# Sixteen experts on one core: gate, up and down by three products of high and low parts, with the way down moved behind the next expert's gate and up

**Profiler page.** How to read it: one execution, slowest core, us unless ns; L and a number is a source line. 1 busy time by engine, 2 the same in 40 slices (tenths; PEclk the granted TensorE clock), 3 DMA queues, 4 the chain that set the end, 5 groups by cost and what they waited for, 6 DMA issues and landing times.

```text
span 2863.9 us, 30233 instructions
## 1 busy us (share of the span) xinstructions
PE 2580.2 (90%) x11744; PEld 1956.3 (68%) x11744; DVE 1157.0 (40%) x1664; ACT 801.4 (28%) x1110; POOL 161.5 (6%) x165
## 2 busy tenths in 40 slices
PE   5899886899999489999997999978999999799996
PEld 3674464677777258666875888856866787588885
DVE  5635564000000431354346655333135434655533
ACT  3432313010000142233233433313223323433331
POOL 0001100000000100331000000000033100000000
PEclk8995596899999789899998999989989999899998
DMA  6535041688888413101221222221210122122221
GB/s 238 191 117 206 1 179 50 254 317 319 316 313 311 185 54 117 41 7 59 89 103 45 102 97 95 103 75 67 103 48 1 70 93 88 59 94 98 103 89 45
DMA packets 55809, 353.75 MB, mean 124 GB/s; under 512 B 6016, under 2 KB 6656, under 8 KB 19328
## 3 DMA queue, kind: packets, MB, share of 16 engines
q1 hardware_dynamic: 40464, 294.67, 27.8%
q10 hardware_dynamic: 8640, 30.08, 2.8%
q0 software_dynamic: 6576, 27.26, 2.4%
HBM read 319.49 MB, written 32.51 MB: 123 GB/s over the span
## 4 chain that ended last, share of the span: by engine, by line
PE 44%; issue 40%; DVE 4%; POOL 2%; ACT 2%; DMA 1%; POOLq 0%; DVEq 0%; ACTq 0%
PE lin L870 9%; PE lin L629 7%; PE lin L630 6%; PE lin L643 5%; PE lin L882 5%; PE attn L729 3%; PE score L704 2%; PE trans L715 2%; PE lin L634 2%; POOL y L1861 1%; DVE rstd L1375 1%; PE sums L674 1%; PE sums L669 1%; PE score L701 1%; PE lin L807 0%
## 5 line engine op out<-in xcount | busy, mean ns | idle before, releaser
L629 PE MATMUL lin<-h_r,ring_r 128*128 128x512 f32 x1584 | 626.7, 396 | 46.5 <-ACT h_r L1053 35.7
L630 PE MATMUL lin<-h_r,ring_r 128*128 128x512 f32 x1584 | 622.0, 393 | 0.0
L1505 DVE TENSOR_TENSOR ring_r<-ring,ring_r 128x2048 fp32r<-128x2048 f32 x138 | 316.2, 2292 | 559.1 <-ACT ring_r L1049 559.0
L629 PEld LDWEIGHTS lin<-h_r,ring_r 128*128 128x128 f32 x1584 | 301.0, 190 | 123.7 <-ACT h_r L1053 31.0
L643 PE MATMUL lin<-low_r,ring_r 128*128 128x512 f32 x1392 | 350.1, 391 | 1.9
L630 PEld LDWEIGHTS lin<-h_r,ring_r 128*128 128x128 f32 x1584 | 301.4, 190 | 62.0
L1049 ACT CAST ring_r<-ring 128x2048 fp32r<-128x2048 f32 x138 | 262.4, 1902 | 166.1 <-PE lin L634 105.5
L643 PEld LDWEIGHTS lin<-low_r,ring_r 128*128 128x128 f32 x1392 | 261.3, 188 | 63.2 <-DVE low_r L1511 9.8
L870 PEld LDWEIGHTS lin<-y,ring 128*128 128x128 f32 x2304 | 262.6, 194 | 11.0 <-issue 11.0
L870 PE MATMUL lin<-y,ring 128*128 128x128 f32 x2304 | 263.0, 277 | 2.1 <-DVE y L1741 1.1
L1327 ACT ACTIVATE ob<-lin,lvec 128x512 f32<-128x512 f32 x88 | 68.7, 781 | 301.6 <-PE lin L643 243.7
(11 more groups left out here) (287 smaller groups left out, 3151.5 us busy)
## 6 DMA issues: line engine op xcount, KB each, us to landing
ring<-in_weights SPq DMA_DIRECT2D x281, 1024.0 KB, 4.9
slots_in<-nab POOLq DMA_DIRECT2D x1, 13312.0 KB, 42.6
y<-slots_in ACTq DMA_DIRECT2D x20, 512.0 KB, 3.6
slots_out<-ob ACTq DMA_DIRECT2D x18, 512.0 KB, 8.7
nab<-in_na_bias ACTq DMA_DIRECT2D x12, 448.0 KB, 3.3
slots_out<-nab POOLq DMA_DIRECT2D x1, 3072.0 KB, 48.4
x<-in_xT ACTq DMA_DIRECT2D x1, 2048.0 KB, 10.9
outT<-x POOLq DMA_DIRECT2D x1, 2048.0 KB, 6.6
```

What stands on the lines that cost most here:

```text
L629: pe.matmul(acc, wh, high(k), start=(k == 0), stop=False)
L630: mm = pe.matmul(acc, wl, high(k), start=False, stop=False)
L1505: dve.tensor_tensor(ring_r[:, slot, :], ring[:, slot, :], whole(ring_r[:, HIGH_SLOT[ph.name][c], :]), ALU.subtract).then_inc(*w_low.on(ph, c))
```

**Starting point.**

| what | value |
|---|---|
| time of the three runs | 2856.5, 2861.3, 2867.2 us (median 2861.3) |
| the profiled execution | span 2863.9 us; no time of its own is given beside the span |
| mean granted clock of TensorE | 0.924 |
| PE, PEld busy | 2580.2 us (90%), 1956.3 us (68%) |
| DVE, ACT, POOL busy | 1157.0 us (40%), 801.4 us (28%), 161.5 us (6%) |
| DMA | 353.75 MB, mean 124 GB/s |
| chain that ended last | PE 44%, issue 40%, DVE 4% |

**Task.**

```python
def hierarchical_moe(u, w_grp, b_grp, w_exp, b_exp, w_e_gate, w_e_up, w_e_down):
    ...
    comb = jnp.sum(jax.nn.one_hot(expert_id, N_EXPERTS, dtype=jnp.float32)
                   * top_w[..., None], axis=1).astype(t.dtype)
    y = jnp.zeros_like(t)
    for e in range(N_EXPERTS):
        h = jax.nn.silu(t @ w_e_gate[e]) * (t @ w_e_up[e])
        y = y + comb[:, e:e + 1] * (h @ w_e_down[e])
    return y.reshape(b, s, d)
```

**Modification.**

- Gate and up now keep the rows stationary and move the weights in 512 columns. Each expert's gate, up and down are computed by three products of parts: 8 x 3, 8 x 3 and 8 x 3 products for a tile. The weight stream for gate and up changes its layout to the moving one.
- Each chunk is split: ACT copies the high part into `tile_high` (in `big` and `low`, free at that time), DVE subtracts it in place in the ring. The turned rows and the hidden values are split in the same way.
- The hidden values now have the tokens on the partitions, so four more transposes turn them (`turn_hidden`).
- Stage M is straight code. In it TensorE goes gate(e), transposes of the rows of e+1, transposes of the hidden values of e-1, up(e), down(e-1). The stream's order becomes gate, up of e, then down of e-1. The transposes use PSUM banks of their own (`score`, `trans`), and down uses `attn`.
- `xt` becomes two buffers, `sil` and `hid` one each. Stage O has its own order and loads all six slots from a stream of 12 chunks a trip. A small table of the router moves from `big` to `low`, and `slots_in` has one tile more.

```diff
...
-M_TRIPS = EXPERTS // TILES_PER_TRIP
-TRIPS = {"A": 1, "M": M_TRIPS, "O": 0, "B": 1, "L": LAYERS}
+TRIPS = {"A": 1, "M": 1, "O": 0, "B": 1, "L": LAYERS}
...
+M_CHUNKS = [("g", 0, i) for i in range(2)] + [("u", 0, i) for i in range(2)] + [
+    x for e in range(1, EXPERTS) for x in
+    [(n, e - (n == "d"), i) for n in PARTS for i in range(2)]] + [("d", EXPERTS - 1, i) for i in range(2)]
+O_CHUNKS = [(n, u, i) for n, u in (("g", 0), ("u", 0), ("g", 1), ("u", 1), ("d", 0), ("d", 1)) for i in range(2)]
...
@@ SP
+            for c in range(RING, len(M_CHUNKS)):
+                sp.wait_ge(*tile_used(M, M_CHUNKS[c - RING]))
+                load(c % RING, tile_chunk(M_CHUNKS[c]))
...
@@ PE
+            def gate_or_up(ph, n, e):
+
+                name = ph.name
+                full, bank = ((gate_full, 0), (up_full, 1))[n == "u"]
+                for i in range(2):
+                    wh, wl = tile_parts(ph, (n, e, i))
+                    for q in range(4):
+                        k = 4 * i + q
+                        kh, kl = (b[e % 2][:, k // 4, (k % 4) * P:(k % 4 + 1) * P] for b in (xg_high, xg_low))
+                        pe.matmul(lin[:, bank, :], kh, wh[:, q * S:(q + 1) * S], start=(k == 0), stop=False)
+                        pe.matmul(lin[:, bank, :], kh, wl[:, q * S:(q + 1) * S], start=False, stop=False)
+                        mm = pe.matmul(lin[:, bank, :], kl, wh[:, q * S:(q + 1) * S], start=False, stop=(k == KB - 1))
+                    mm.then_inc(*(first_used[name].on(ph, (n, e, 0)) if i == 0 else full[name].on(ph, e)))
...
+            turn_rows(M, 0, (xt_in[0], 16))
...
+            for e in range(EXPERTS):
+                pe.wait_ge(*xg_ready["M"].by(M, (e, 1)))
+                if e >= 1:
+                    pe.wait_ge(*sil_ready["M"].by(M, e - 1))
+                gate_or_up(M, "g", e)
+                turn_rows(M, e + 1, (xt_in[(e + 1) % 2], 16 * ((e + 1) // 2 + 1)))
+                if e >= 1:
+                    turn_hidden(M, e - 1)
+                gate_or_up(M, "u", e)
+                if e >= 1:
+                    if e >= 2:
+                        pe.wait_ge(*yt_ready["M"].by(M, (e - 2, 1)))
+                    down(M, e - 1)
+            turn_hidden(M, EXPERTS - 1)
+            pe.wait_ge(*yt_ready["M"].by(M, (EXPERTS - 2, 1)))
+            down(M, EXPERTS - 1)
...
             with pe.Fori(0, n_trips) as j:
                 ph = Phase("O", j)
                 for e in range(2):
-                    expert_tile(ph, e, (xt_in, j * 32 + 16 * (EXPERTS + e + 2)))
+                    if e == 1:
+                        pe.wait_ge(*xg_ready["O"].by(ph, (1, 1)))
+                        pe.wait_ge(*sil_ready["O"].by(ph, 0))
+                    gate_or_up(ph, "g", e)
+                    if e == 0:
+                        turn_rows(ph, 1, (xt_in[1], j * 16 + 16 * (EXPERTS // 2 + 1)))
+                    else:
+                        turn_hidden(ph, 0)
+                    gate_or_up(ph, "u", e)
+                down(ph, 0)
+                turn_hidden(ph, 1)
+                turn_rows(ph, 2, (xt_in[0], j * 16 + 16 * (EXPERTS // 2 + 2)))
+                pe.wait_ge(*yt_ready["O"].by(ph, (0, 1)))
+                down(ph, 1)
...
@@ ACT
+            for t in range(2):
+                act.dma_start(xt[t], slots_in[t * P:(t + 1) * P, :]).then_inc(xt_in[t], 16)
+            split_tile(M, chunk_pair("g", 0) + chunk_pair("u", 0))
+            turned(M, 0)
+            act.dma_start(xt[0], slots_in[2 * P:3 * P, :]).then_inc(xt_in[0], 16)
+            split_tile(M, chunk_pair("g", 1))
+            for e in range(EXPERTS):
+                if e >= 1:
+                    act.wait_ge(*hid_ready["M"].by(M, e - 1))
+                silu(M, e)
+                turned(M, e + 1)
+                act.dma_start(xt[(e + 1) % 2], slots_in[(e + 3) * P:(e + 4) * P, :]).then_inc(xt_in[(e + 1) % 2], 16)
+                if e >= 1:
+                    hidden(M, e - 1)
+                    split_tile(M, chunk_pair("d", e - 1))
+                    if e + 1 < EXPERTS:
+                        split_tile(M, chunk_pair("g", e + 1))
+                    if e >= 2:
+                        act.wait_ge(yt_out, 16 * (e - 1))
+                if e + 1 < EXPERTS:
+                    split_tile(M, chunk_pair("u", e + 1))
+                if e >= 1:
+                    rows_store(M, e - 1, e - 1)
+            hidden(M, EXPERTS - 1)
+            split_tile(M, chunk_pair("d", EXPERTS - 1))
+            store(M, EXPERTS - 1, EXPERTS - 1, 16 * (EXPERTS - 1))
...
+                split_tile(ph, O_CHUNKS[0:4])
+                silu(ph, 0)
+                turned(ph, 1)
+                rows_load(1, j * 2 + (EXPERTS + 3))
+                split_tile(ph, O_CHUNKS[4:8])
+                act.wait_ge(*hid_ready["O"].by(ph, 0))
+                silu(ph, 1)
+                hidden(ph, 0)
+                split_tile(ph, O_CHUNKS[8:10])
+                store(ph, 0, j * 2 + EXPERTS, j * 32 + 16 * EXPERTS)
+                hidden(ph, 1)
+                split_tile(ph, O_CHUNKS[10:12])
+                turned(ph, 2)
...
@@ DVE
+            for e in range(EXPERTS):
+                turned(M, e + 1)
+                if e >= 1:
+                    hidden(M, e - 1)
+                    split_tile(M, chunk_pair("d", e - 1))
+                    if e + 1 < EXPERTS:
+                        split_tile(M, chunk_pair("g", e + 1))
+                gated(M, e)
+                if e + 1 < EXPERTS:
+                    split_tile(M, chunk_pair("u", e + 1))
...
```

333 lines of the change are left out of this document (194 added, 139 removed).

**Effect.** The edit saved 2.3% of the run time.

The changed kernel takes **2796.7 us** (median of four runs, 2794.4 to 2798.2), the kernel before, beside it, 2863.4 (four runs, 2856.5 to 2867.2). The ratio is 0.977, 95% interval 0.975 to 0.979. The forecast was 2804, range 2788 to 2832. The profiled execution took 2796.16 us and has a span of 2794.2, against 2863.9 before: 69.7 us less, where 57.0 were forecast.

What follows compares the result with a forecast made beforehand. TensorE's own instruction time was taken to bound the expert tiles; a later first gate, tile 0, fourteen tiles at 18.4 and the drain end the experts 57.0 us earlier, 2806.9, less 2.6 to the median: 2804 us, range 2788 to 2832.

Steps and rivals of the forecast that it cites:

- TensorE after: Expert tile on TensorE: 72 products of 512 columns, 16.32 us, plus twelve transposes, 1.80, give 18.1 us, also the floor.
- Order: Within a tile of M: subtracted down, gate and up chunks ready 0.1, 0.9 and 2.8 us before TensorE wants them.
- At nothing: Zero block, router table, register loads, later stages and loop M as straight code priced at 0; straight code at most 15 us.
- The handoff: Rival in M: a late chunk holds ScalarE's queue and TensorE, 1 us a tile, T = 19.4, total 2818; chance 0.17.
- the slot loop: Rival in M: refilling one ring slot sets the tile from a 15.4 us landing; at 17.8, total 2892; chance 0.05.
- The transfers as a bound: Rival in M: DMA at 363 GB/s sets the tile, T = 20.2, 25 us more, total 2829; chance 0.12.
- first scatter to first gate: Start of the experts: casts and subtractions put the first gate at 522.0 instead of 514.9, 7.1 us later.
- tile 0: First expert tile, with no way down behind it and 2.75 us of low clock: 14.8 us.
- T = 18.4: Tile in M: TensorE's 18.1 us plus 0.3 for semaphores, transfers taken as hidden; fourteen such tiles.
- The end: From the start of tile 15 to the last down: 85.6 us, with idle gaps and clock loss, ending at 880.0.
- The gaps: Last three tiles: TensorE idle 6.1, 7.0, 3.2 and 5.0 us while casts, copies and subtractions finish.
- The clock: Last three tiles: gaps may drop TensorE to 1.2 GHz, costing 0 to 8.3 us (3 x 2.75), taken as 4.

Runs made afterwards that it cites:

- half-chunk kernel: Changed kernel with half of each chunk neither loaded, cast nor subtracted from the seventh chunk of M on, all products kept: 2794.4 us.
- spare products alone: Changed kernel plus unread products of ones on TensorE, 26 ahead of the first gate and 20, 24, 10, 17 in the four late gaps: 2783.4 us.
- way down right behind: Changed kernel with the old order in M, each expert's down right after its own gate and up, products by parts kept: 2827.0 us.
- one whole product: Changed kernel with each three products by parts replaced by one product of 32-bit operands, layout, order, casts and subtractions kept: 2871.8 us.
- start and drain: Changed kernel with ScalarE's first casts ahead of the wait for the scatters, and casts and subtractions in the last tiles moved earlier: 2775.5 us.
- start held, and drain: Kernel with early casts and reordered last tiles, plus VectorE waiting for GpSimd's last scatter issue before it subtracts: 2773.2 us.
- the same with spare products (60; 74): Kernel with VectorE held and last tiles reordered, plus 60 or 74 unread products before the first transposes and some in two gaps: 2770.3; 2770.1 us.
- the two products: Changed kernel with the product of low rows or hidden values with high weights left out, 48 products a tile instead of 72: 2773.7 us.

**Why the prediction was right.**

The main steps stand. **TensorE after**: 72 products at 0.227, twelve transposes, nothing late. **Order**: the margins of 0.1 and 0.9 us held, TensorE waited 0.9 us for VectorE in twelve tiles. **At nothing**: the straight code cost nothing that can be seen; a flat 17.67 in the half-chunk kernel leaves no room for it. The rivals are settled, too. The handoff has no microsecond; the slot loop, in which a landing of 11.5 us would begin to hold a tile of 18.4, never closed, since no refill in M took over 9.0 us to land; the products ran at full clock in M. The transfers as a bound were the closest: right in kind, at 417 and not 363 GB/s. That they stayed hidden was near to luck, since they are level with TensorE's real sum. The Trainium skill, DMA: Bandwidth & Descriptors, Bandwidth, with its share of 358 GB/s for a core, was 2.7 us a tile too high (20.5 against 17.8); the trace decides against it as a bound here. The same section of the Trainium skill gives that share for both cores of a pair streaming and measured 425 GB/s with one, which is the case that the 413 to 417 GB/s here are near.

Against the forecast the experts' stretch came out 10 us shorter. By the steps of the prediction:

| step | forecast | measured | difference |
|---|---|---|---|
| first scatter to first gate | 27.0 (522.0 - 495.0) | 26.9 | -0.1 |
| tile 0 | 14.8 | 14.2 | -0.6 |
| fourteen tiles | 257.6 | 249.5 | -8.1 |
| tile 15 to the last product | 85.6 | 86.5 | +0.9 |
| last product to the gather's small instruction | 9.7 (946.65 - 937.0) | 7.6 | -2.1 |

**The tile, T = 18.4, was too large by 0.58.** The term of the transposes was mis-sized: three groups of four at 0.60 each, 1.80, by the printed durations of the earlier trace rows, but in a row and with other work behind them they take 1.35. And in place of the 0.3 for the semaphores stand 0.15, which is what went with half of the transfers, casts and subtractions. Both errors are of one kind: a duration or an idle time in front of a pipeline was added as though it were a distance. The prediction itself said that this could give back some microseconds, and kept 8 us of range for it; that was the right size.

**The end was right as a sum, with two terms wrong.** The gaps were forecast at 6.1, 7.0, 3.2 and 5.0 (21.3) and are 5.5, 6.4, 3.0 and 4.7 (19.6). The clock was taken at 4, half its bound, "because the gaps are shorter". It cost 6.7 us, 1.4 to 1.9 behind each gap, by the products' own starts with and without spare products. (By the four stretches above it would be 8 x (0.28 + 0.26 + 0.21 + 0.21) = 7.7, but these count low clock before the first product too.) The bound of 8.3 was three times 2.75, for four gaps. With 1.7 less for the gaps and 2.7 more for the clock the forecast of 85.6 becomes 86.6, where 86.5 are measured. Even the gap of 3.0 us brought products 0.43 apart, at 1.2 GHz. The Trainium skill, TensorE: Matmul & The Clock Gate, Part 1, read strictly (the default state is the throttled one) gave the full 8.3, 1.6 too much where 4 is 2.7 too little, and is the nearer of the two here; the spare products show the cause and not only the time.

**What was not in the sum**: the small instruction comes 6.7 us after the last store's issue (871.99 to 878.69), 2 us sooner than before. No edit was aimed at it, and over the kernels of this study that time is 6.4 to 8.9 us; it is 8.8 with the spare products alone, so the 2 us are no part of the change that is shown.

**Where the gain comes from**, in us a tile: 23.20 before; 21.9 with whole products and all else of the change; 20.4 with the parts but the way down right behind; 17.82 with both; 28.2 with parts in 128 columns. The parts are worth 4.1 with the order there and the order 2.6 with the parts there. Fourteen tiles are 75 us; tile 0, whose way down comes later, adds 12 (14.2 where it was 23.3 + 2.75), the last store 2. The start takes back 7.0 (26.9 where it was 19.9), the last three tiles 15.3 (86.5 where they were 71.2). That is 67, as measured.

| kernel | median, us | experts' stretch | fourteen tiles, mean |
|---|---|---|---|
| before | 2863.4 | 451.7 | 23.20 |
| changed | 2796.7 | 384.6 | 17.82 |
| way down right behind | 2827.0 | 418.5 | 20.40 |
| one whole product | 2871.8 | 461.2 | 21.91 |
| start and drain | 2775.5 | 361.9 | 17.74 |
| spare products alone | 2783.4 | 375.9 | 17.68 |
| start held, and drain | 2773.2 | 360.6 | 17.80 |
| the same with spare products (60; 74) | 2770.3; 2770.1 | 358.0; 359.5 | 17.74; 17.81 |

Left open: why 0.11 us is the distance of narrow products (weight loads or rate); why single tiles reach 18.8 us in kernels at the transfer limit; which of TensorE and the transfers is the higher in M; why narrow products ran for 66 us without a pause at the lower clock; and what moves the time from the last store to the small instruction between 6.4 and 8.9 us.

**What to carry to other kernels.**

When a product is cut in parts, its width decides: at 512 moving columns three parts cost 0.68 us against 0.86 for the whole, at 128 columns 0.33 against 0.22 (all at full clock). Once a loop is at two bounds at once (here 17.67 us of TensorE and 17.6 to 17.9 of transfers), taking work off one of them gives nothing, and the start and the drain are the place: some 23 of the 27 us still found here lay in casts, stores and waits that stood in order ahead of what TensorE waited for, with the slower products behind the gaps. Where TensorE has to stand still for some microseconds ahead of a long group, price the gap with the slower products behind it, and fill it with spare products if it can't be closed.

**What was not expected of the hardware.**

- **VectorE slows GpSimd's DMA issues**: beside subtractions of 128x2048 an indirect scatter takes 1.90 to 2.43 us to issue, otherwise 0.96; beside ScalarE's casts it keeps 0.96.
- **One core moved 417 GB/s** over 210 us with a DMA share at 1, and still ran TensorE at 95%.
- **The clock falls after short rests.** Groups behind idle times of 2.98 us, of 2.69, and of 3.25 and 1.76 with eight transposes in between, had products 0.43 apart from the start or the third on. One behind 1.89 us had them from the seventh on, while others behind 1.71 us and, with spare products ahead, 2.00 us kept 0.23. Products of ones hold it up as well as real ones do.
- **TensorE ran for 66 us without a pause at the lower clock.** These were parts with 128 columns, at a granted clock of 0.50; in the changed kernel the products of the first gate were 0.23 apart again from the twelfth on. The cause was not tried apart.
- **The stages ahead vary on their own**: the first scatter came between 491.0 and 496.5 us, and at 492.1 and 495.6 in two kernels with the same code up to there (the two products and the half chunks). Totals of single profiles hide edits of a few us.
